# One MoE layer kernel: expert results added straight into the output, without a table of sums and its copy at the end

**Profile.** One profiled execution on the slowest core, in us unless ns is written; L12 is line 12 of the kernel. 1 busy time (PEld: TensorE's weight loads), 2 busy tenths in 40 slices (PEclk: granted clock), 3 DMA queues, 4 the chain that ended last, 5 costly groups with the idle time before them and its releaser, 6 DMA issues.

```text
span 1469.7 us, 20515 instructions
## 1 busy us (share of the span) xinstructions
PE 1403.0 (95%) x6711; PEld 1132.0 (77%) x6775; DVE 1253.0 (85%) x1030; ACT 1010.7 (69%) x851; POOL 341.7 (23%) x423
## 2 busy tenths in 40 slices
PE   5999899599999999999999999999999999999994
PEld 4878689278888888888888888888888888888883
DVE  6745653789999999999999999999999999999992
ACT  5765662367777777777777777777777777777771
POOL 6000010223322222222222222222222222222221
PEclk9999999699999999999999999999999999999997
DMA  9222003689999999999999999999999999999963
GB/s 289 87 86 87 29 15 125 216 342 378 380 370 367 366 372 368 377 370 373 372 374 372 372 375 368 372 372 369 369 373 370 371 376 371 374 374 377 372 224 86
DMA packets 133124, 455.07 MB, mean 310 GB/s; under 512 B 11785, under 2 KB 26154, under 8 KB 133037
## 3 DMA queue, kind: packets, MB, share of 16 engines
q1 hardware_dynamic: 120508, 422.23, 76.0%
q0 software_dynamic: 11152, 27.29, 8.3%
q10 hardware_dynamic: 1440, 5.24, 0.9%
HBM read 441.74 MB, written 24.51 MB: 317 GB/s over the span
## 4 chain that ended last, share of the span: by engine, by line
PE 90%; ACT 4%; DVE 3%; issue 1%; DMA 0%; POOL 0%; POOLq 0%; ACTq 0%; SPq 0%; DVEq 0%
PE acc L365 27%; PE acc L367 27%; PE acc L366 27%; PE acc L1566 2%; PE acc L1573 2%; PE acc L1610 2%; PE acc L1432 1%; ACT prob L843 1%; DVE lo L1005 1%; ACT hi L715 1%; PE acc L1521 0%; DMA xres<-in_x 0%; PE acc L1418 0%; DVE small L1135 0%; DVE v_sb L1020 0%
## 5 line engine op out<-in xcount | busy, mean ns | idle before, releaser
L1005 DVE TENSOR_TENSOR lo<-raw,hi 128x2048 fp32r<-128x2048 f32 x398 | 909.0, 2291 | 72.5 <-ACT hi L715 72.4
L715 ACT ACTIVATE hi<-raw 128x2048 fp32r<-128x2048 f32 x398 | 763.3, 1919 | 291.1 <-PE acc L367 286.7
L365 PE MATMUL acc<-hi,xt_hi 128*128 128x512 f32 x1024 | 423.7, 414 | 1.1 <-DVE lo L1005 1.1
L367 PE MATMUL acc<-hi,xt_lo 128*128 128x512 f32 x1024 | 402.0, 393 | 0.0
L366 PE MATMUL acc<-lo,xt_hi 128*128 128x512 f32 x1024 | 401.8, 392 | 0.0
L365 PEld LDWEIGHTS acc<-hi,xt_hi 128*128 128x128 f32 x1024 | 193.3, 189 | 45.7 <-DVE lo L1005 2.1
L367 PEld LDWEIGHTS acc<-hi,xt_lo 128*128 128x128 f32 x1024 | 192.9, 188 | 44.0
L366 PEld LDWEIGHTS acc<-lo,xt_hi 128*128 128x128 f32 x1024 | 193.4, 189 | 37.7
L365 PE MATMUL acc<-hi,at_hi 128*128 128x512 f32 x512 | 206.2, 403 | 0.0
L366 PE MATMUL acc<-lo,at_hi 128*128 128x512 f32 x512 | 202.2, 395 | 0.0
L367 PE MATMUL acc<-hi,at_lo 128*128 128x512 f32 x512 | 201.4, 393 | 0.0
(11 more groups left out here) (263 smaller groups left out, 1463.0 us busy)
## 6 DMA issues: line engine op xcount, KB each, us to landing
raw<-in_w SPq DMA_DIRECT2D x384, 1024.0 KB, 7.4
raw<-in_w_in SPq DMA_DIRECT2D x10, 1024.0 KB, 10.5
raw<-in_w_out SPq DMA_DIRECT2D x4, 1024.0 KB, 4.9
sum_rows<-xres ACTq DMA_DIRECT2D x5, 512.0 KB, 10.4
xres<-in_x SPq DMA_DIRECT2D x4, 512.0 KB, 7.6
h_rows<-h ACTq DMA_DIRECT2D x4, 512.0 KB, 2.8
out<-sum_rows SPq DMA_DIRECT2D x4, 512.0 KB, 6.0
xg<-h_rows,tok_idx POOLq DMA_INDIRECT x34, 6.5
```

The lines of the kernel that those rows point to most:

```text
L365: pe.matmul(out_ap, weights[0], moving[0], start=first, stop=False)
L367: return pe.matmul(out_ap, weights[1], moving[0], start=False, stop=last)
L715: sc.activation(hi[s][:], raw[slot][:], ACT.Copy).then_inc(hi_ready, 1)
L1005: dve.tensor_tensor(lo[slot][:], raw[slot][:], hi[s][:].bitcast(F32), ALU.subtract).then_inc(lo_vec, 1)
```

**Timings so far.**

- median of 3 runs: 1469.53 us (1469.03 to 1471.11)
- the profiled execution's own time: 1471.36 us
- its span in the profile: 1469.7 us
- granted TensorE clock, mean of the span: 0.985 of full speed
- busy share: TensorE, VectorE, ScalarE, GpSimd: 95%, 85%, 69%, 23%
- chain that ended last: TensorE, ScalarE, VectorE, DMA: 90%, 4%, 3%, 0%
- HBM read and written: 441.74 MB, 24.51 MB

**Reference program.**

```python
def moe_ffn(h, ...):                      # 512 tokens, 1024 columns, 32 experts
    top_val, top_idx = lax.top_k(logits, TOP_K)      # 4 experts for each token
    gates = jax.nn.softmax(top_val, axis=-1)
    ...
    act = gate * jax.nn.sigmoid(1.702 * gate) * (up + 1.0)
    y = act @ w2[e] + b2[e]               # for each block of one expert's tokens
    ...
    y = jax.ops.segment_sum(y_sorted, tok, num_segments=n_tok)   # 4 gated rows a token
x = x + moe_ffn(rms_norm(x, norm2_g), ...)
```

**Change tried.** The scatters add into `out` itself, which ScalarE's queue fills from `xres` in four transfers instead of five. The table `sum_rows` is gone. The index bound is 511 instead of 639, and an index above it is no longer an error: such a row is skipped. SyncE has no copy and no wait at its end; the wait for the last scatter stands at the end of TensorE's program.

```diff
-    sum_rows = nc.dram_tensor("sum_rows", (T + SLOTS, D), F32, kind="Internal").ap()
...
-        out_stored = sem("out_stored")
...
-            sp.wait_ge(y_stored, 16 * n_items + 16)
-            for t in range(NT):
-                sp.dma_start(out[0, P * t:P * (t + 1), :], sum_rows[P * t:P * (t + 1), :]).then_inc(out_stored, 16)
-            sp.wait_ge(out_stored, 16 * NT)
...
             def scatter(n):
 
-                pool.wait_ge(sums_stored, 16 * (NT + 1))
+                pool.wait_ge(sums_stored, 16 * NT)
                 pool.wait_ge(y_idx_ready, n)
                 pool.wait_ge(y_copied, n)
-                pool.indirect_dma_start(sum_rows, bass.IndirectOffsetOnAxis(ap=y_idx[:, 0:1], axis=0), y_sb[:], None,
-                                        bounds_check=T + SLOTS - 1, oob_is_err=True, compute_op=ALU.add)\
+                pool.indirect_dma_start(out[0], bass.IndirectOffsetOnAxis(ap=y_idx[:, 0:1], axis=0), y_sb[:], None,
+                                        bounds_check=T - 1, oob_is_err=False, compute_op=ALU.add)\
                     .then_inc(y_stored, 16)
...
-            for t in range(NT + 1):
-                sc.dma_start(sum_rows[P * t:P * (t + 1), :], xres[:, t % NT, :]).then_inc(sums_stored, 16)
+            for t in range(NT):
+                sc.dma_start(out[0, P * t:P * (t + 1), :], xres[:, t, :]).then_inc(sums_stored, 16)
...
                 times_w2(loop_chunk(n_items, j), j)
+            pe.wait_ge(y_stored, n_items * 16 + 16)
```

**Predicted.** The prediction took TensorE to set the loop's pace and the tail to set the end: 1469.5 - 9.1 (copy and its wait removed) - 0.5 (shorter last scatter) = 1459.9 us, range 1457.5 to 1461.5.

**After the run.**

| | before | after |
|---|---|---|
| median of 7 runs | 1469.53 us | 1465.21 us |
| span of the profiled execution | 1469.7 us | 1464.3 us |
| GpSimd's DMA queue (q0), whole kernel | 11152 packets, 27.29 MB | 11152 packets, 18.40 MB |

The account below looks back on a forecast made before the run.

Parts of the forecast that it names:

- the loop does not change: Loop over items: TensorE, busy 199.32 of 200 us, sets the pace, so skipping empty rows buys next to nothing.
- GpSimd's room to spare: In the loop: GpSimd waits 276.5 us for scatters to land but 361.9 us for TensorE's next product.
- the whole stretch from 1460.59: Tail: removing SyncE's copy issues (2.52 us), landing wait (6.2 us) and gap to the span's end saves 9.1 us.
- 0.5 us for a shorter last scatter: Tail: with roughly half its rows gone, the last scatter was estimated to take 0.5 us less.
- most of the 6 us does not depend on the rows written: Tail: about 6 us from the last scatter's start to SyncE's issue, most of it fixed latency.
- the wait on TensorE costs nothing: Tail: TensorE reading the last scatter's semaphore should cost no more than it did on SyncE.

**Why the forecast was too large.**

**Main cause.** The end of the changed kernel is set by GpSimd's closing DRAIN, an instruction that the wrapper puts at the end of each engine's program, and that ends here about 9 us after GpSimd's last work: at 1464.05 of a span of 1464.3. In the trace of the kernel before it ended at 1465.13, unseen behind the copy, with which SyncE was through at 1469.54. So removing the copy gave the 4.4 us between the two and not the 9.1 us from the copy's first issue to the end. Three changes show it as the cause. With only the copy left out of the kernel before and every scatter as it was, the time was 1465.56 us, and DRAIN ended last. With the final wait of the changed kernel moved onto GpSimd, so that DRAIN began only after the last scatter had landed, the kernel took 1470.96 us against 1465.21, and DRAIN took 8.85 us. With the last scatter left out of the changed kernel, in a single execution, GpSimd's last work ended 10.4 us earlier (1444.56 against 1454.99) and the span fell by 10.7 us, DRAIN still ending last; 1.2 us of both falls were there before the missing scatter.

**Right: the loop does not change.** The forecast said that TensorE sets the pace and that skipped rows buy nothing there. TensorE is busy for 199.26 of the 200 us from 600 to 800 after and for 199.32 before, and from the third gather to the last scatter it is 1134.5 us in both. With the skip alone, the copy kept, the kernel took 1469.73 us, ratio to the kernel before 0.9997 (0.9988 to 1.0007). GpSimd's room to spare, on which the forecast leaned, is there within the loop but not at its start: with a stop of 8.1 us put just ahead of the loop, the loop took 4.9 us longer in a single execution.

**Wrong, the step that failed: that removing the copy takes off "the whole stretch from 1460.59", 9.1 us.** SyncE issued the copy at 1460.59, and the span ended at 1469.7. The forecast took the last scatter's landing as the next thing to set the end once the copy was gone, and so gave the copy's full length as the gain. It did not ask what else was still under way in that stretch. The page shows GpSimd busy for 23%, the timeline shows its last bar ending at 1455.92, and neither holds this DRAIN. The record was there in the trace of the kernel before (min/median/max ns, then the start in us):

```profile
L80 POOLq DRAIN  x1: 11013/11013/11013, 1454.1 to 1454.1; - x1
```

Its end, 1454.11 + 11.01 = 1465.1, is a floor under every change that touches SyncE's tail alone. SyncE's own DRAIN ended at 1469.54, and the same 0.2 us to the end of the span follow whichever is last, so the sum would have been 1469.5 - 4.4 = 1465.1 us; measured were 1465.21.

**Wrong in size: 0.5 us for a shorter last scatter.** Its bytes fell by half (0.52 to 0.27 MB), but its packets stayed 144, and from its start to its being seen it took 6.14 us with the skip alone and 6.25 us without. And that 0.1 us is not on the path either once DRAIN ends last. That most of the 6 us does not depend on the rows written was right.

**Right: the wait on TensorE costs nothing.** TensorE saw the scatter at 1459.5, 6.1 us after its start, as SyncE had done after 6.25, and its own closing DRAIN took 8 ns.

**The DRAINs of the other engines, and what a bar shows.** Behind its final wait SyncE's closing DRAIN took 13 ns in the kernel before, and TensorE's 8 ns in the changed one. GpSimd's took 8,852 ns when it began with no DMA of GpSimd's under way, and 10,867 ns in the changed kernel, where it began ahead of the scatter's bar. The Trainium skill, page "VectorE: DVE Perf Modes", section "The DRAIN you can't avoid", says of the wrapper's DRAINs that they are about 12 ns, constant, on all five engines. The traces agree for SyncE and TensorE and differ for GpSimd; the measurement decides. The last scatter's bar ends at 1454.99, and the DMA engines move its data from 1455 to 1459. The Trainium skill, page "Perfetto Trace Analysis", section "DMA Instruction — SWDGE (GPSIMD)", says that a GpSimd DMA's bar ends when the last descriptor is written and not when the data has moved; the trace agrees as to the data.

**What stays open.** What DRAIN does in its 9 us. It is not the last scatter's landing, and not a cost of the first long use. A DRAIN of GpSimd took 0.18 us at the kernel's start, 0.8 us after plain DMAs alone and a long idle time, 6.8 us right behind the third gather and 8.4 to 9.2 us at the end in six kernels, each but the first counted from the end of the work ahead of it. Whether the number of indirect DMAs, their descriptors, one still in flight or the time since the last DMA sets the length between 0.8 and 9 us was not tried.

**What to carry to other kernels.**

Before a tail is priced at its full length, list for every engine when its last instruction ends, those of the sequencer too (DRAIN, branches, semaphores): the gain ends at the second-latest of them. In the five kernels here in which DRAIN follows straight on a last scatter, it ended 8.4 to 9.2 us after the scatter's bar, and another engine had seen the scatter land within the first 4.7 us of them. Put the final wait on another engine, as this change does: on GpSimd, ahead of its DRAIN, the two add up (5.7 us more by the medians, 4.7 us counted from the last scatter's start).

**What the runs showed of the hardware.**

- GpSimd's closing DRAIN ended 8.4 to 9.2 us after its last work in six kernels, and took 8.85 us from its own start where it began after the last scatter had landed, while SyncE's and TensorE's took 8 to 13 ns after their final waits.
- A row that an indirect DMA skips by its index bound still costs a packet: 11152 packets on the queue with and without the skip, 27.29 MB against 18.40. In the loop, where the DMA engines are full, the median from a scatter's issue to its landing went from 12.3 to 11.5 us.
- One 8.1 us stop of GpSimd just ahead of the loop made the loop 4.9 us longer in a single execution, more than the whole gain of 4.3 us, although GpSimd is busy for only 25% of the span.
